# Two narrow products with the weights stationary, and two stages that turn their whole input at entry

**Profile.** How to read it: one execution, slowest core, us unless ns; L and a number is a source line. 1 busy time by engine, 2 the same in 40 slices (tenths; PEclk the granted TensorE clock), 3 DMA queues, 4 the chain that set the end, 5 groups by cost and what they waited for, 6 DMA issues and landing times.

```text
span 2087.0 us, 26791 instructions
## 1 busy us (share of the span) xinstructions
PE 1967.5 (94%) x9568; PEld 1651.9 (79%) x9568; DVE 1249.6 (60%) x1646; ACT 984.3 (47%) x1442; POOL 106.7 (5%) x124
## 2 busy tenths in 40 slices
PE   9999977999999999699999999996989999989998
PEld 7887766888878888488888887875978888878886
DVE  5554487555556558755555464877646556655554
ACT  6444434544455455654444444553355543334454
POOL 1000043000000000000000000010000011200000
PEclk9999899999999999999999998999999999999999
DMA  7655331565576655145565554541125553326453
GB/s 226 190 182 183 91 108 44 160 185 187 188 229 211 189 181 178 35 151 184 187 186 189 172 181 137 162 121 51 41 81 164 158 166 106 121 91 209 155 183 120
DMA packets 215924, 317.36 MB, mean 152 GB/s; under 512 B 16642, under 2 KB 115192, under 8 KB 215568
## 3 DMA queue, kind: packets, MB, share of 16 engines
q1 hardware_dynamic: 212704, 306.76, 46.8%
q0 software_dynamic: 3056, 9.20, 1.4%
q10 hardware_dynamic: 64, 0.02, 0.0%
HBM read 314.87 MB, written 3.16 MB: 152 GB/s over the span
## 4 chain that ended last, share of the span: by engine, by line
PE 86%; DVE 8%; ACT 4%; issue 2%; DMA 0%; SPq 0%; DVEq 0%; POOL 0%; ACTq 0%; POOLq 0%
PE acc L769 49%; PE acc L774 24%; PE tp L729 4%; PE tp L1093 1%; PE tp L858 1%; PE mx L1093 1%; DVE w_lo L1824 1%; DVE arena L2239 1%; ACT w_hi L1308 1%; PE mx L939 1%; ACT arena L1334 1%; DVE arena L2036 1%; PE mx L1229 1%; PE mx L1230 1%; DVE x L1892 0%
## 5 line engine op out<-in xcount | busy, mean ns | idle before, releaser
L1824 DVE TENSOR_TENSOR w_lo<-w_raw,w_hi 128x1024 fp32r<-128x1024 f32 (+1 forms) x589 | 715.2, 1221 | 535.3 <-ACT w_hi L1308 533.4
L1308 ACT ACTIVATE w_hi<-w_raw 128x1024 fp32r<-128x1024 f32 (+1 forms) x589 | 613.6, 1048 | 635.5 <-PE acc L774 612.2
L769 PE MATMUL acc<-w_hi,norm_hi 128*128 128x512 f32 (+3 forms) x1536 | 486.4, 398 | 11.1 <-DVE norm_lo L1843 10.5
L769 PE MATMUL acc<-w_hi,norm_lo 128*128 128x512 f32 (+3 forms) x1536 | 473.2, 389 | 0.0
L774 PE MATMUL acc<-w_lo,norm_hi 128*128 128x512 f32 (+3 forms) x1536 | 406.8, 388 | 0.0
L769 PEld LDWEIGHTS acc<-w_hi,norm_lo 128*128 128x128 f32 x1536 | 291.4, 192 | 60.3
L769 PEld LDWEIGHTS acc<-w_hi,norm_hi 128*128 128x128 f32 x1536 | 284.3, 193 | 66.5 <-DVE norm_lo L1843 10.4
L774 PEld LDWEIGHTS acc<-w_lo,norm_hi 128*128 128x128 f32 x1536 | 288.6, 192 | 58.7
L769 PE MATMUL acc<-w_hi,inner_hi 128*128 128x512 f32 (+1 forms) x864 | 268.3, 392 | 2.6 <-issue 1.5
L769 PE MATMUL acc<-w_hi,inner_lo 128*128 128x512 f32 (+1 forms) x864 | 263.8, 387 | 0.0
L774 PE MATMUL acc<-w_lo,inner_hi 128*128 128x512 f32 (+1 forms) x864 | 226.8, 384 | 0.0
(11 more groups left out here) (279 smaller groups left out, 1434.4 us busy)
## 6 DMA issues: line engine op xcount, KB each, us to landing
w_raw<-in_ffn_w_gu SPq DMA_DIRECT2D x352, 256.0 KB, 3.0
w_raw<-in_ffn_w_down SPq DMA_DIRECT2D x88, 512.0 KB, 4.5
w_raw<-in_pool_w_in SPq DMA_DIRECT2D x64, 512.0 KB, 3.7
w_raw<-in_gdn_w_in SPq DMA_DIRECT2D x48, 512.0 KB, 3.8
w_raw<-in_pool_w_out SPq DMA_DIRECT2D x32, 512.0 KB, 4.3
w_raw<-in_mla_w_in SPq DMA_DIRECT2D x26, 512.0 KB, 3.7
w_raw<-in_gla_w_in SPq DMA_DIRECT2D x24, 512.0 KB, 3.6
w_raw<-in_diff_w_in SPq DMA_DIRECT2D x24, 512.0 KB, 4.4
```

The source lines that it names most:

```text
L769: pe.matmul(acc_of(g, i, part, tok, 0, w), t[:, tile * SEQ + tok * P:tile * SEQ + (tok + 1) * P], b_hi, start=t is hi and k + kk == 0, sto ...
L1308: act.activation(slot(w_hi, g, i, p, 0, n), slot(w_raw, g, i, p, 0, n), ACT.Copy).then_inc(S["rounded"], 1)
L1824: dve.tensor_tensor(slot(w_lo, g, i, p, 0, n), slot(w_raw, g, i, p, 0, n), slot(w_hi, g, i, p, 0, n).bitcast(F32), ALU.subtract).then_inc( ...
```

**Starting point.**

| | us |
|---|---|
| median of 3 runs | 2088.68 (2088.15 to 2090.65) |
| the profiled execution's own time | 2088.82 |
| its span | 2087.0 |
| TensorE matmuls busy | 1967.5 (94%) |
| TensorE weight loads busy | 1651.9 (79%) |
| VectorE busy | 1249.6 (60%) |
| ScalarE busy | 984.3 (47%) |
| TensorE's share of the chain that ended last | 86% |
| granted TensorE clock, mean | 0.971 of full |

**Task.**

```python
SEQ, D_MODEL = 256, 1024

def rmsnorm(x, g):
    xf = x.astype(jnp.float32)
    y = xf * lax.rsqrt(jnp.mean(xf * xf, axis=-1, keepdims=True) + EPS)
    return (y * g.astype(jnp.float32)).astype(x.dtype)

def gla_mixer(h, w_in, w_gate2, b_gate, o_norm_g, w_out):
    proj = h @ w_in
    q, k, v, g, lr = jnp.split(proj, [GLA_QK, 2 * GLA_QK, 2 * GLA_QK + GLA_V, 2 * GLA_QK + 2 * GLA_V], axis=-1)   # lr: 32 columns
    ...

def gdn_mixer(h, w_in, conv_w, a_log, dt_bias, norm_g, w_out):
    proj = h @ w_in
    qkv, gate, b_raw, a_raw = jnp.split(        # b_raw, a_raw: 8 columns each, together "ba"
        proj, [GDN_CONV_CH, GDN_CONV_CH + GDN_V, GDN_CONV_CH + GDN_V + GDN_HEADS], axis=-1)
    qkv = jax.nn.silu(causal_depthwise_conv(qkv, conv_w))
    ...
    beta = jax.nn.sigmoid(b_raw.astype(f32))
    g = -jnp.exp(a_log.astype(f32)) * jax.nn.softplus(a_raw.astype(f32) + dt_bias.astype(f32))
    ...

def mla_mixer(h, pos, w_in, q_norm_g, w_uq, kv_norm_g, w_ukv, w_out):
    proj = h @ w_in
    cq, ckv, k_rope, gate = jnp.split(          # k_rope: 64 columns, "kr"
        proj, [MLA_Q_LORA, MLA_Q_LORA + MLA_KV_LORA, MLA_Q_LORA + MLA_KV_LORA + MLA_ROPE], axis=-1)
    ...
    k_rope = rope(k_rope[:, :, None, :], pos)
    ...
```

**Modification.** The products ba and kr get a function of their own, `narrow`: the 16 or 64 weight columns are the stationary operand and 256 tokens move, so that the product comes out turned (columns on partitions) and takes 24 matmuls in place of 48. VectorE copies it out of PSUM, TensorE turns it back (`turn_narrow`), and VectorE then applies `rstd` (`take_narrow`). For ba this turning back stands behind the first chunk of the next product; for kr it stands behind the turning of cq. The product lr keeps its form. In the two stages whose first product has one chunk (gla and gdn), TensorE turns all outstanding units before that product, and ScalarE and VectorE take units 2 and 3 before the squares and the square root.

```diff
--- before.py
+++ after.py
@@ -437,7 +437,7 @@
         first = at["gdn"][1]
         for name, cols in dict(ba=TT * 2 * GDN_H, beta=TT * GDN_H, z=TT * GDN_H, soft=TT * GDN_H, g=TT * GDN_H, a_log=GDN_H, dt=GDN_H,
                                rate=GDN_H, reach=2 * GDN_H, neg_in=GDN_H, norms=2 * TT * GDN_H, inv_norms=2 * TT * GDN_H,
-                               beta_k=TT * GDN_H, o_scale=TT * GDN_H).items():
+                               beta_k=TT * GDN_H, o_scale=TT * GDN_H, ba_t=SEQ).items():
             gdn_t[name] = stage_const[:, first:first + cols]
             first += cols
 
@@ -481,7 +481,7 @@
             return bank(mx, n % 4) if n % 4 < 2 else bank(tp, n % 4 - 2)
 
         half_rope = MLA_ROPE // 2
-        mla_t = tiles(dict(cq=TT * MLA_QL, ckv=TT * MLA_KVL, kr=TT * MLA_ROPE, krd=TT * P, cos=TT * half_rope, sin=TT * half_rope,
+        mla_t = tiles(dict(cq=TT * MLA_QL, ckv=TT * MLA_KVL, kr=TT * MLA_ROPE, kr_t=SEQ, krd=TT * P, cos=TT * half_rope, sin=TT * half_rope,
                            ang=TT * half_rope, turns=TT * half_rope, kz=2 * SEQ, gate=TT * MLA_H * MLA_DV, q=2 * TT * 2 * MLA_QK,
                            kv=3 * TT * BANK, rr=2 * TT * P, rope_tmp=4 * TT * P // 2, qn=2 * SEQ, qr=SEQ, kn=2 * SEQ,
                            e=2 * 3 * P, pt=2 * 3 * P, pos=TT, posf=TT, small=32))
@@ -674,7 +674,7 @@
                     see["mla_roped"].wait(pool)
 
                 see["mla_trig_ready"].take(pool, 2)
-                wait_evacuated(pool, G["mla.kr"], 0)
+                see["mla_kr_ready"].take(pool)
                 rope(mla_t["kr"].rearrange("p (t a d) -> p t a d", t=TT, a=1).to_broadcast([P, TT, 2, MLA_ROPE]),
                      mla_t["krd"].rearrange("p (t a d) -> p t a d", t=TT, a=2))
                 for i in range(MLA_H // 2):
@@ -777,6 +777,32 @@
                     if between is not None:
                         between(p)
 
+            def narrow(g, need=None):
+
+                wait_bank(g, 0, 0)
+                pe.wait_ge(S["rounded"], g.chunk(0, 0) + 1)
+                w = g.parts[0][1]
+                dst = acc_of(g, 0, 0, 0, 0, SEQ)[0:w, :]
+                for k in range(KD):
+                    if need is not None and k % 2 == 0:
+                        need(k)
+                    for t in norm_t:
+                        pe.matmul(dst, slot(w_hi, g, 0, 0, k * w, w), t[:, k * SEQ:(k + 1) * SEQ], start=t is norm_hi and k == 0, stop=False)
+                pe.wait_ge(S["split"], SLOTS + g.chunk(0, 0) + 1)
+                for k in range(KD):
+                    last = pe.matmul(dst, slot(w_lo, g, 0, 0, k * w, w), norm_hi[:, k * SEQ:(k + 1) * SEQ], start=False, stop=k == KD - 1)
+                last.then_inc(S["chunk_used"], 1)
+
+            def turn_narrow(g, src):
+
+                wait_evacuated(pe, g, 0)
+                w = g.parts[0][1]
+                see["tp_free"].wait(pe, back=1)
+                for tok in range(TT):
+                    last = pe.transpose(bank(tp, see["tp_ready"].n % 2, tok * w, w), src[0:w, tok * P:(tok + 1) * P], ident[0:w, 0:w])
+                see["tp_ready"].up(last)
+                see["tp_free"].n += 1
+
             norm_units = {}
 
             def turn_x(st, units):
@@ -791,11 +817,12 @@
 
             def norm(st):
 
-                turn_x(st, [u for u in (0, 1) if (st, u) not in norm_units])
+                late = (1, 2) if first_product[st].n > 1 else ()
+                turn_x(st, [u for u in range(KD // 2) if (st, u) not in norm_units and u - 1 not in late])
 
                 def need(k):
                     u = k // 2
-                    if u in (1, 2):
+                    if u in late:
                         turn_x(st, [u + 1])
                     turned(norm_units[st, u])
                 return need
@@ -1033,7 +1060,7 @@
                 qt, kt, v, gate, taps, sq, state = (gdn_t[n] for n in ("qt", "kt", "v", "gate", "conv", "sq", "state"))
                 upto, after, ones = (stage_const[:, n * P:(n + 1) * P] for n in range(3))
                 need = norm("gdn")
-                product(ba_g, 0, norm_t, need=need)
+                narrow(ba_g, need)
                 qk_blocks = 2 * GDN_QK // BANK
 
                 def conv(u):
@@ -1125,6 +1152,8 @@
                 blocks = qkv_g.times
                 steps = dict(conv=conv, after_conv=after_conv, decay=decay, reach=reach, score=score, invert=invert, step=step_of,
                              gate=gate_chunk, evac=lambda n: None)
+                gdn_under[0, 0] = [("turn_ba", 0)]
+                steps["turn_ba"] = lambda _: turn_narrow(ba_g, gdn_t["ba_t"])
                 for i in range(blocks):
                     product(qkv_g, i, norm_t, between=lambda p: [steps[name](n) for name, n in gdn_under.get((i, p), [])])
                     if 0 < i < blocks - 1:
@@ -1186,11 +1215,12 @@
                 product(cq_g, 0, norm_t, 0, need=need)
                 product(cq_g, 0, norm_t, 1)
                 product(ckv_g, 0, norm_t)
-                product(kr_g, 0, norm_t)
+                narrow(kr_g)
                 c0 = see["tp_ready"].n
                 wait_evacuated(pe, cq_g, 0, 1)
                 for u in range(MLA_QL // P // 2):
                     turn_tokens(mla_t["cq"], MLA_QL, 2 * u)
+                turn_narrow(kr_g, mla_t["kr_t"])
                 product(gate_g, 0, norm_t)
                 wait_evacuated(pe, ckv_g, 0)
                 for u in range(MLA_KVL // P // 2):
@@ -1272,7 +1302,7 @@
                     if i < pairs:
                         product(pairs_g, i, inner_t, 0, need=(lambda k: turned(c0 + k // 2)) if i == 0 else None, between=turns)
                         product(pairs_g, i, inner_t, 1, k0=MLA_QL // P,
-                                need=(lambda k: turned(c0 + 3 + k // 2)) if i == 0 else None)
+                                need=(lambda k: turned(c0 + 4 + k // 2)) if i == 0 else None)
                     else:
                         turns(0)
                     if 0 <= i - 2 < pairs:
@@ -1353,11 +1383,15 @@
                 g = first_product[st]
                 if st not in begun:
                     norm_part(st, (0, 1))
+                if g.n == 1:
+                    norm_part(st, (2, 3))
+                    feed.to(g.chunk0 + SLOTS)
+                    squares(st)
+                    return
                 feed.to(g.chunk0 + SLOTS)
                 squares(st)
                 norm_part(st, (2,))
-                if g.n > 1:
-                    feed.to(g.chunk0 + SLOTS + 1)
+                feed.to(g.chunk0 + SLOTS + 1)
                 norm_part(st, (3,))
 
             def finish(g):
@@ -1585,6 +1619,7 @@
                 qk_blocks, units = 2 * GDN_QK // BANK, 2 * qkv_g.times
                 norm("gdn")
                 feed.before_evac(ba_g, 0)
+                plain_units(1)
                 feed.before_evac(qkv_g, 0)
 
                 see["gdn_z_ready"].take(act)
@@ -1870,11 +1906,14 @@
                 g = first_product[st]
                 if st not in begun:
                     norm_part(st, (0, 1))
-                feed.to(g.chunk0 + SLOTS)
-                norm_part(st, (2,))
-                if g.n > 1:
+                if g.n == 1:
+                    norm_part(st, (2, 3))
+                    feed.to(g.chunk0 + SLOTS)
+                else:
+                    feed.to(g.chunk0 + SLOTS)
+                    norm_part(st, (2,))
                     feed.to(g.chunk0 + SLOTS + 1)
-                norm_part(st, (3,))
+                    norm_part(st, (3,))
                 rms()
 
             def residual(g, weight):
@@ -1914,6 +1953,23 @@
                     last = dve.tensor_scalar(dst[:, c0:c0 + w], acc_of(g, i, 0, tok, 0, w), rstd[:, tok:tok + 1], scale,
                                              ALU.mult, ALU.mult)
                 last.then_inc(S["dve_evac"], 1)
+
+            def narrow_evac(g, dst):
+
+                wait_block(dve, g, 0)
+                w = g.parts[0][1]
+                dve.tensor_copy(dst[0:w, :], acc_of(g, 0, 0, 0, 0, SEQ)[0:w, :]).then_inc(S["dve_evac"], 1)
+
+            def take_narrow(g, dst):
+
+                see["tp_ready"].take(dve)
+                w = g.parts[0][1]
+                for tok in range(TT):
+                    last = dve.tensor_scalar(dst[:, tok * w:(tok + 1) * w], bank(tp, unit(), tok * w, w), rstd[:, tok:tok + 1], None, ALU.mult)
+                    if tok == 0:
+                        step.up(last)
+                see["tp_free"].up(last)
+                see["tp_free"].wait(dve)
 
             def ffn(st):
                 up, down = G[f"{st}.up"], G[f"{st}.down"]
@@ -2204,11 +2260,12 @@
                 v, gate, conv, block_t = (gdn_t[n] for n in ("v", "gate", "conv", "block"))
                 qk_blocks, units = 2 * GDN_QK // BANK, 2 * qkv_g.times
                 norm("gdn")
+                feed.before_evac(ba_g, 0)
+                narrow_evac(ba_g, gdn_t["ba_t"])
```

(10 more changed lines are left out.)

**Estimate beforehand.** TensorE was taken to bound all three places; 8.5 us (delta rule), 4 us (gated linear attention) and 0.7 us (latent attention) sum to 13.2 us, giving 2075.5 us, range 2069.5 to 2081.5.

**Effect.** The edit saved 0.71% of the run time.

| | before | after |
|---|---|---|
| median, us | 2088.89 (4 runs) | 2074.78 (4 runs, 2072.56 to 2075.30) |
| ratio | | 0.9929, 95% interval 0.9913 to 0.9944 |
| span of the profiled execution, us | 2087.0 | 2073.5 |
| TensorE clock granted, mean | 0.971 | 0.975 |

What follows compares the result with a forecast made beforehand.

Steps and rivals of the forecast that it cites:

- the gain would reach the end: Whole kernel: most of the 13.2 us sum was expected to reach the end, everything behind being paced by TensorE.
- Delta rule, predicted 8.5 us: Delta-rule entry: narrow product 7.6 us earlier, minus 0.3 us for turning back, plus half of 2.6 us on the following chunk.
- The step that said the narrow product would be done near 6 us behind the start of the last write of `x`: Delta-rule entry: narrow product done near 1277.5 instead of 1285.1, 7.6 us less.
- The turn and the matmuls that it named: Delta-rule entry: two remaining units turned at once at 1272.8, taking 1.3 us; 24 new matmuls need about 2.9 us.
- The mis-sized term: Delta rule, following 512-column chunk: saves up to another 2.6 us if the clock stays high; half of it counted.
- Gated linear attention, predicted 4 us: First-mixer entry: keeps its 48 narrow products but loses the wait; 4 us saved of a stretch that took 7.00 us.
- The step that the clock would still fall: Gated linear attention entry: PE activity stays thin, so the clock probably still falls; 4 us saved there.
- Latent attention, predicted 0.7 us: Latent attention: product almost 3 us shorter, but ScalarE's roots end only at 1642.84 and the turn needs a bank; 0.7 us.
- The second reason that the prediction gave: Latent attention: the new turn needs a free transposing bank, one of two limits holding the gain to 0.7 us.
- The slower outcome that was named: Both entries: idle TensorE falls to half clock one chunk longer, 2.6 us each; VectorE waits too; 2094 us, slower chance 0.02.

**Why the prediction was right, and where its terms were off.**

It said 2075.5 us, and the kernel took 2074.78 us. The sum came that close because two misses partly cancelled: the delta rule gave 1.5 us more than forecast, gated linear attention 0.8 us less. That the gain would reach the end held: the three places gained 13.8 us, the span shrank by 13.5 us.

**The main cause.** Of the 13.5 us by which the span shrank, 10.0 us lie at the entry of the delta rule: from VectorE's last write of `x` to the second wide chunk (512 columns) of the product behind the narrow one it took 19.09 us before and takes 9.13 us now. The early turn alone, the whole input turned before the narrow product and that product in its old form, brought this stretch to 15.38 us, so it is worth 3.7 us. The new form of the product, the weights stationary and 256 tokens moving, brings the other 6.2 us, and they divide: with the matmuls of the delta rule's narrow product issued twice, 48 as in the old form, the stretch took 10.87 us, so their number is worth 1.7 us; the other 4.5 us (15.38 less 10.87) are the form at an equal number. There the granted clock is 1.00 in both windows with 256 moving columns, and 0.73 and 0.55 with 16. The low clock is charged twice: on the narrow product and on the wide chunk behind it (5.04 us against 2.97 us). Whether the 256 moving columns or the 16 stationary ones make the difference, no run shows.

**Neither half does it alone.** With the new form but the old turning inside the product, TensorE waited 3.90 us, the clock was 0.50 behind the wait and the stretch took 14.13 us. The parts alone give 3.7 and 5.0 us, together 10.0 us. That the clock is held at this place only in the kernels with both parts is plain from the granted clock, and the further 1.3 us fit that. Single traces vary by as much as 1.6 us where the clock falls, so their size is uncertain.

**Delta rule, predicted 8.5 us, measured 10.0.** The step that said the narrow product would be done near 6 us behind the start of the last write of `x` held: it took 6.16 us (1268.18 to 1274.34) where it had taken 13.81 us (1271.46 to 1285.27). The turn and the matmuls that it named end at 1277.0 by its own figures and not at 1277.5; the half microsecond between had no source, and in the trace TensorE waits 0.45 and 0.14 us inside the product. The mis-sized term is the wide chunk behind it. It was entered at half of 2.6 us, because the prediction left open whether the clock would stay high, less 0.3 us for turning the product back: 1.0 us. The clock stayed at 1.00, and chunk and turning back together took 2.97 us in place of 5.28 us (1285.27 to 1290.55), 2.3 us less. (The terms of this place make 8.6 us; 8.5 was entered.)

**Gated linear attention, predicted 4 us, measured 3.2.** Here only the wait went; the product keeps its 48 matmuls of 32 columns. The step that the clock would still fall held: the product's second part ran at 0.51. The fall came after some 18 matmuls, near 201.7, and the other 30 of the 48 paid it, against 32 before: the clock gave almost nothing back, and what was gained is the wait of 3.5 us, less some 0.8 us of longer idle ahead of the turns. With the same instructions at this place the kernel with the early turn alone gained 4.8 us, so the 0.8 us miss lies within what one trace scatters.

**Latent attention, predicted 0.7 us, measured 0.6.** The product of 64 columns took 2.7 us (1624.20 to 1626.93) in place of 5.7 us, as the sum had it (almost 3 us less), and the time was lost again in a wait. From the end of the product before, VectorE takes ckv, and then ScalarE's squares, a rounding of weights, a table load (1.28 us) and two roots run, whatever TensorE does: the roots end 5.6 us behind the start of kr in both kernels (1642.84 less 1637.28, 1629.92 less 1624.37). TensorE finishes earlier and waits 3.64 us there. The second reason that the prediction gave, the free bank for the new turn, is not seen to cost anything in the changed kernel: the turn follows the third turn of cq directly. (With the delta rule's matmuls issued twice it waits 0.22 us for VectorE, so the bank is hardly earlier than needed.) The 0.6 us are those of two traces: with the old form of kr the stretch took 13.29 us and, in the kernel with the early turn alone, 14.89 us; with the new form it took 12.66, 12.90 and 12.92 us.

**The slower outcome that was named** did not show: TensorE is idle for 1.38 us at the head of both entries, some 0.8 us longer than before, but at the delta rule the clock stays at 1.00, and VectorE copies the product out and takes the turned result during the next wide chunks. The weight load of the turning back waits 0.35 us for the copy; the matmuls show no pause there.

**What the Trainium skill adds.** The Trainium skill (TensorE: Matmul & The Clock Gate, What's actually happening) says that the low clock is the engine's default and that its own recent activity releases it. The traces agree for the wait: 0.50 behind an idle of 3.51 us, 1.00 at the same place after the change, where the longest idle is 1.38 us. They add that a stream of 16-column matmuls without a pause did not keep the clock up, and one of 256-column matmuls did.

The same page of the Trainium skill (LDWEIGHTS (loading the stationary operand)) says that a weight load takes time by its columns. The records agree in direction, not in proportion: loads of 128, 64 and 16 columns show about 188, 135 and 100 ns.

**What to carry to other kernels.**

Where TensorE's clock falls around a product with few output columns, try it with its weights stationary and the tokens moving: here the price of the thin form was 4.5 us of lower clock, against 1.7 us for twice the matmuls. Do it together with taking the wait out of the same place, since here the clock fell behind a wait of 3.5 us with the old form and of 3.9 us with the new one, and keep work that is needed only at the product's exit, such as squares and roots, behind the work that feeds the product. Where another engine's chain ends last, as ScalarE's roots do at latent attention, a product that is 3 us shorter gives 0.6 us. And compare stretches of the trace with the granted clock beside them, not totals alone: with the matmuls issued twice the entry took 1.7 us longer and the total came out the same (2075.36 against 2074.78 us).

**What the runs showed of the hardware that was not expected.**

The clock fell in the middle of an unbroken stream of matmuls: with 16 moving columns each, issued every 0.11 us, the distance from pair to pair went from 0.22 to 0.42 us about 2.5 us into the product, with no wait in it (the kernel with the early turn alone). And 256 moving columns, after a wait of 3.90 us, did not avert the fall, but the clock was back sooner: the wide chunk behind showed 0.79 where it had shown 0.51. At full clock a matmul of 256 columns with 16 or 64 stationary ones was followed by the next after 0.11 to 0.12 us, no slower than one of 16 columns with 128 stationary ones (0.11 us): the wide moving side came without a price.
